# Keys' sums of squares from rounded products, the root last in the rotation, and the heads' buffers cleared by VectorE

## The diff under test

VectorE clears `qT` and the open part of `prob` and makes `fold`, which GpSimd did. For keys 0 to 6, ScalarE makes a rounded copy of the squares (`k_hi`), VectorE the rest (`k_lo`), and TensorE sums both with the rounded block matrix `blk_r`: four rounded products in place of the float32 ones; key 7 keeps the float32 sum. In the rotation the cosine product, the shuffle, the sine product and the sum come first, and the product with the inverse root comes last; ScalarE's logarithm of key m waits for the end of rotation m-1. The low parts of key block 3 and of query block (3, 0) go from GpSimd to VectorE, that of (2, 3) from VectorE to GpSimd. In the heads, `query_scale` comes before `add_groups`.

```diff
@@ -154,7 +154,7 @@
 RAW_SLOT = raw_slots()
 RAW_TURN = [RAW_SLOT[2:n + 1].count(RAW_SLOT[n]) for n in range(BLOCKS)]
 RAW_LAST = {slot: max(n for n in range(BLOCKS) if RAW_SLOT[n] == slot) for slot in set(RAW_SLOT)}
-HEAD_LOW = [AT_KQ["q", 2, 1]] + [AT_KQ["q", i, 3] for i in range(2, PAIRS)]
+HEAD_LOW = [AT_KQ["k", 3], AT_KQ["q", 2, 1], AT_KQ["q", 3, 0]] + [AT_KQ["q", i, 3] for i in range(3, PAIRS)]
 
 
 
@@ -328,6 +328,11 @@
             for j, n in enumerate(("raw_g", "k_square", "r_k", "shuf", "turned_k")))
         assert K_AT + 5 * ROW <= U_FREE
 
+        H_R = at("H_R", [P, KT, NK], F32R, H_AT)
+        blk_r = H_R[:, 0, S // PIECES:Q0]
+        k_hi, k_lo = (H_R[:, j:j + 4, OWN:OWN + NK // 4] for j in (0, 4))
+        assert OWN == Q0 + P and Q0 - S // PIECES == P
+
 
         qsq = at("qsq", [P, GROUPS * P], F32, glu_at)
         off = r_at
@@ -366,6 +371,9 @@
 
         def halves(ap):
             return ap.rearrange("p (h n) -> p h n", h=2)
+
+        def fours(ap):
+            return ap.rearrange("p (a n) -> p a n", a=4)
 
         def two(b):
             return halves(bank(b, 2))[:, :, 0:HK]
@@ -738,11 +746,6 @@
                 if n == B_GATE + 2:
 
                     pool.wait_ge(n_lo, 2 * KT)
-                if n == AT_KQ["q", 1, 3]:
-                    pool.wait_ge(gemm_done, AT_KQ["k", PAIRS - 1] + 1)
-                    pool.memset(qT[:, :, :, :, :].rearrange("p b c g n -> p (b c g n)"), 0.0).then_inc(qt_zero, 1)
-                    pool.memset(prob[:, :, 0:OPEN], 0.0).then_inc(qt_zero, 1)
-                    pool.tensor_tensor(fold[:, :], ident[:, 0:ROWC], ident[:, ROWC:P], ALU.add).then_inc(qt_zero, 1)
                 if n in HEAD_LOW:
                     continue
                 if n in ACT_HI:
@@ -981,11 +984,22 @@
 
 
             def key_stat(m):
-                pe.wait_ge(k_eps, m + 1)
+                if m < PAIRS - 1:
+                    pe.wait_ge(k_eps, 2 * (m + 1))
+                else:
+                    pe.wait_ge(k_eps, 2 * m + 1)
                 if m:
                     pe.wait_ge(k_root, m)
                 else:
                     pe.wait_ge(r_copied, 1)
+                if m < PAIRS - 1:
+                    for squares in (k_hi, k_lo):
+                        for h in range(2):
+                            last = pe.matmul(STAT[:, h, :].rearrange("p (a n) -> p a n", a=2), blk_r,
+                                             squares[:, 2 * h:2 * h + 2, :], start=squares is k_hi,
+                                             stop=squares is k_lo, skip_group_check=True)
+                    last.then_inc(k_stat, 1)
+                    return
                 add_stat(blk[:, :], halves(k_square[:, :]), LAST_STAT if m == PAIRS - 1 else STAT, True, True, k_stat)
 
             def project(pair, j0, j1):
@@ -1003,7 +1017,7 @@
 
             for m in range(PAIRS):
                 if m >= 3:
-                    pe.wait_ge(k_sq, m - 1)
+                    pe.wait_ge(k_sq, 2 * m - 3)
                 else:
 
                     pe.wait_ge(v_ready, TILES + V_BANKS.index(K_ACC[m]) + 2)
@@ -1015,7 +1029,7 @@
                         pe.wait_ge(u1_low, 1)
                         pe.wait_ge(k_sq, 1)
                     project(0, m - 2, m - 1)
-            pe.wait_ge(k_sq, PAIRS - 1)
+            pe.wait_ge(k_sq, 2 * PAIRS - 3)
             project(1, 0, 3)
 
             def turn_queries(pair):
@@ -1553,14 +1567,19 @@
                 acc = two(K_ACC[m])
                 act.wait_ge(gemm_done, AT_KQ["k", m] + 1)
                 if m >= 2:
-                    act.wait_ge(k_step, 4 * (m - 2) + 1)
+                    act.wait_ge(k_step, 4 * (m - 2) + 2)
                 act.activation(halves(gained[m % 2][:, :]), acc, ACT.Copy, scale=vec(V_KG)).then_inc(k_gain, 1)
                 if m:
-                    act.wait_ge(k_stat, m)
+                    act.wait_ge(k_eps, 2 * m)
                 act.activation(halves(k_square[:, :]), acc, ACT.Square).then_inc(k_sq, 1)
 
                 for n in HI_WITH_KEY[m]:
                     weights_hi(n)
+                if m < PAIRS - 1:
+                    act.wait_ge(k_eps, 2 * m + 1)
+                    if m:
+                        act.wait_ge(k_stat, m)
+                    act.activation(k_hi, fours(k_square[:, :]), ACT.Copy).then_inc(k_sq, 1)
                 if m == PAIRS - 2:
                     query(0)
                 if m == PAIRS - 1:
@@ -1571,7 +1590,7 @@
                 root = LAST_ROOT if m == PAIRS - 1 else r_k
                 act.wait_ge(k_stat, m + 1)
                 if 0 < m < PAIRS - 1:
-                    act.wait_ge(k_step, 4 * (m - 1) + 1)
+                    act.wait_ge(k_ready, m)
                 tables(LOG_EXP)
                 act.activation(halves(root[:, :]), LAST_STAT if m == PAIRS - 1 else STAT, ACT.Ln).then_inc(k_log, 1)
                 if m == PAIRS - 1:
@@ -1886,8 +1905,13 @@
             turn = list(range(ROPE // 2, ROPE)) + list(range(ROPE // 2)) + list(range(ROPE, 32))
             def key_eps(m):
 
-                dve.wait_ge(k_sq, m + 1)
+                dve.wait_ge(k_sq, 2 * m + 1)
                 dve.tensor_tensor(k_square[:, :], k_square[:, :], eps_row, ALU.add).then_inc(k_eps, 1)
+
+            def key_low(m):
+
+                dve.wait_ge(k_sq, 2 * (m + 1))
+                dve.tensor_tensor(k_lo, fours(k_square[:, :]), k_hi.bitcast(F32), ALU.subtract).then_inc(k_eps, 1)
 
             half = ROPE // 2
 
@@ -1994,54 +2018,68 @@
                 dve.tensor_tensor(gsin[:, :, to:to + half], by_head(qgain)[:, :, source:source + half],
                                   spread(qcs[:, sine:sine + half], half), ALU.mult).then_inc(rope_set, 1)
 
+            dve.wait_ge(v_high, KT)
+            dve.tensor_copy(blk_r, blk[:, :]).then_inc(rope_set, 1)
             dve.wait_ge(eps_row_set, 1)
             key_eps(0)
+            dve.wait_ge(rope_set, 4)
+            key_low(0)
             def rotate(m, steps=range(5)):
 
+                raw = gained[m % 2][:, :]
                 for step in steps:
                     if step == 0:
                         dve.wait_ge(k_gain, m + 1)
-                        dve.wait_ge(k_root, m + 1)
+                        if m + 1 < PAIRS - 1:
+                            key_eps(m + 1)
+                        dve.tensor_tensor(keys[:, m, :], raw, cos[:, :], ALU.mult).then_inc(k_step, 1)
+                    elif step == 1:
                         if m:
                             dve.wait_ge(k_ready, m)
+                        dve.stream_shuffle(shuf[:, :], raw, turn).then_inc(k_step, 1)
+                    elif step == 2:
+                        dve.wait_ge(k_step, 4 * m + 2)
+                        dve.tensor_tensor(shuf[:, :], shuf[:, :], sin[:, :], ALU.mult).then_inc(k_step, 1)
                         if m + 1 < PAIRS - 1:
-                            key_eps(m + 1)
-                        root = LAST_ROOT if m == PAIRS - 1 else r_k
-                        dve.tensor_tensor(turned_k[:, :], gained[m % 2][:, :], root[:, :], ALU.mult).then_inc(k_step, 1)
-                    elif step == 1:
-                        dve.wait_ge(k_step, 4 * m + 1)
-                        dve.tensor_tensor(keys[:, m, :], turned_k[:, :], cos[:, :], ALU.mult).then_inc(k_step, 1)
-                    elif step == 2:
-                        dve.wait_ge(k_step, 4 * m + 1)
-                        dve.stream_shuffle(shuf[:, :], turned_k[:, :], turn).then_inc(k_step, 1)
+                            key_low(m + 1)
                     elif step == 3:
                         dve.wait_ge(k_step, 4 * m + 3)
-                        dve.tensor_tensor(shuf[:, :], shuf[:, :], sin[:, :], ALU.mult).then_inc(k_step, 1)
+                        dve.tensor_tensor(keys[:, m, :], keys[:, m, :], shuf[:, :], ALU.add).then_inc(k_step, 1)
                     else:
+                        root = LAST_ROOT if m == PAIRS - 1 else r_k
+                        dve.wait_ge(k_root, m + 1)
                         dve.wait_ge(k_step, 4 * m + 4)
-                        dve.tensor_tensor(keys[:, m, :], keys[:, m, :], shuf[:, :], ALU.add).then_inc(k_ready, 1)
+                        dve.tensor_tensor(keys[:, m, :], keys[:, m, :], root[:, :], ALU.mult).then_inc(k_ready, 1)
+
+            def query_weights_low(*block):
+                n = AT_KQ[block]
+                dve.wait_ge(w_hi_act, FIRST_PARTS + ACT_HI.index(n) + 1)
+                dve.tensor_tensor(lo_of(n), raw_of(n), hi_of(n).bitcast(F32), ALU.subtract).then_inc(head_split, 1)
 
             for m in range(PAIRS - 2):
                 rotate(m)
+                if m == 0:
+                    query_weights_low("k", 3)
+            dve.wait_ge(gemm_done, AT_KQ["k", PAIRS - 1] + 1)
+            dve.memset(qT[:, :, :, :, :].rearrange("p b c g n -> p (b c g n)"), 0.0).then_inc(qt_zero, 1)
+            dve.memset(prob[:, :, 0:OPEN], 0.0).then_inc(qt_zero, 1)
```

(16 more changed lines are left out.)

## What the kernel has to compute

```python
# layer 0: convolution mixer, output projection, gated embedding -> h
k_sh, v_sh = jnp.split(rmsnorm(h, kv_norm_g) @ w_kv, 2, axis=-1)
k_sh = rope_partial(rmsnorm(k_sh.reshape(B, S, N_HEADS, HEAD_DIM), k_norm_g), pos)   # HEAD_DIM = 64
# layer 1: q (three groups) and a gate from rmsnorm(h) @ w_in_b; per-head norm, rope;
# dilated attention over k_sh, v_sh for 16 heads; gate; output projection; gated embedding

def rmsnorm(x, g):
    xf = x.astype(jnp.float32)
    y = xf * lax.rsqrt(jnp.mean(xf * xf, axis=-1, keepdims=True) + EPS)
    return (y * g.astype(jnp.float32)).astype(x.dtype)

def rope_partial(x, pos):          # the first 16 of a head's 64 features turn
    x1, x2 = xf[..., :half], xf[..., half:ROPE_DIM]
    out = jnp.concatenate([x1 * cos - x2 * sin, x1 * sin + x2 * cos, xf[..., ROPE_DIM:]], axis=-1)
```

## The kernel as it stood

| | |
|---|---|
| time, median of 3 runs | 985.06 us (984.74 to 985.55) |
| profiled execution | 984.51 us, span 982.7 us |
| granted clock of TensorE | 1.0 on all cores (0.999 on two) |
| TensorE busy | 957.5 us (97%) |
| VectorE busy | 693.2 us (71%) |
| GpSimd busy | 656.6 us (67%) |
| ScalarE busy | 467.8 us (48%) |

### One profiled run, no edit

The page is one execution under the profiler, slowest core; times in us unless marked ns, Lnnn a source line. Parts: engine busy times, 40 slices in busy tenths (PEclk is TensorE's granted clock), DMA queues, the critical chain, the costliest instruction groups (busy, mean ns, idle before and its releaser), DMA issues.

```text
span 982.7 us, 13229 instructions; the slowest of 8 cores (980.0 to 982.7 us)
## 1 busy us (share of the span) xinstructions
PE 957.5 (97%) x5008; PEld 831.6 (85%) x5008; DVE 693.2 (71%) x923; ACT 467.8 (48%) x640; POOL 656.6 (67%) x540
## 2 busy tenths in 40 slices
PE   8999999999999999999999999999999999999997
PEld 7687888788788788999999999999877998777763
DVE  6986999999999999999797111267620075699851
ACT  7565446446446446653684000332230334777732
POOL 2058889889889889986996555279465257887400
PEclk9999999999999999999999999999999999999999
DMA  9413112112112112136666222122131213557371
GB/s 255 127 25 98 44 43 80 44 43 79 43 44 79 44 43 80 51 101 198 193 194 200 86 65 65 43 65 91 51 108 65 65 43 105 171 175 217 106 237 42
DMA packets 35519, 96.04 MB, mean 98 GB/s; under 512 B 3584, under 2 KB 12416, under 8 KB 35456
## 3 DMA queue, kind: packets, MB, share of 16 engines
q1 hardware_dynamic: 32144, 86.74, 29.2%
q10 hardware_dynamic: 3312, 8.46, 2.4%
HBM read 88.89 MB, written 6.29 MB: 97 GB/s over the span
## 4 chain that ended last, share of the span: by engine, by line
PE 50%; DVE 28%; POOL 10%; issue 7%; ACT 4%; DMA 1%; SPq 0%; DVEq 0%; ACTq 0%; POOLq 0%
PE psum L775 36%; DVE psum L1767 15%; PE psum L964 7%; POOL part L674 5%; PE psum L1094 3%; POOL W_lo L637 2%; POOL W_lo L640 2%; DVE prob L1951 2%; PE psum L796 1%; DVE W_lo L2033 1%; ACT W_hi L1174 1%; DMA W_raw<-in_w 1%; DVE Y L1771 1%; DVE XN L1648 1%; DVE R L1674 1%
## 5 line engine op out<-in xcount | busy, mean ns | idle before, releaser
L775 PE MATMUL psum<-U,W_hi 128*128 128x512 f32 (+1 forms) x1528 | 375.8, 368 | 7.0 <-DVE glu L1746 2.9
L1767 DVE SCALAR_TENSOR_TENSOR psum<-glu,vecs,psum 128x720 f32<-128x720 f32 x351 | 341.4, 973 | 19.7 <-issue 7.5
L775 PEld LDWEIGHTS psum<-U,W_hi 128*128 128x128 f32 x1528 | 275.2, 188 | 50.7 <-DVE glu L1746 4.3
L640 POOL TENSOR_TENSOR W_lo<-W_raw,W_hi 128x256 fp32r<-128x256 f32 x232 | 208.1, 928 | 52.9 <-ACT W_hi L1174 50.3
L674 POOL TENSOR_TENSOR part<-part,prod 128x720 f32<-128x720 f32 x112 | 195.7, 1747 | 50.8 <-ACT prod L1268 39.4
L775 PE MATMUL psum<-U,W_lo 128*128 128x512 f32 (+1 forms) x764 | 217.8, 366 | 0.0
L775 PEld LDWEIGHTS psum<-U,W_lo 128*128 128x128 f32 x764 | 139.9, 188 | 19.9
L637 POOL TENSOR_TENSOR W_lo<-W_raw,W_hi 128x1024 fp32r<-128x1024 f32 x44 | 105.9, 2409 | 46.3 <-ACT W_hi L1174 46.3
L1268 ACT ACTIVATE prod<-glu,vecs 128x720 f32<-128x720 f32 x112 | 97.5, 891 | 44.2 <-POOL part L674 44.2
L775 PE MATMUL psum<-UK,W_hi 128*128 128x352 f32 x480 | 107.6, 324 | 0.7 <-issue 0.6
L775 PE MATMUL psum<-UK,W_lo 128*128 128x352 f32 x368 | 89.2, 324 | 0.0
(11 more groups left out here) (231 smaller groups left out, 1435.8 us busy)
## 6 DMA issues: line engine op xcount, KB each, us to landing
W_raw<-in_w SPq DMA_DIRECT2D x110, 512.0 KB, 3.5
W<-in_w SPq DMA_DIRECT2D x15, 512.0 KB, 4.9
H<-in_w SPq DMA_DIRECT2D x13, 512.0 KB, 5.1
z_dram<-TMP ACTq DMA_DIRECT2D x15, 352.0 KB, 2.6
XF<-in_xT SPq DMA_DIRECT2D x7, 512.0 KB, 10.0
H<-in_xkT SPq DMA_DIRECT2D x8, 352.0 KB, 6.7
H<-z_dram ACTq DMA_DIRECT2D x4, 352.0 KB, 5.5
H<-z_dram SPq DMA_DIRECT2D x4, 352.0 KB, 3.6
```

The lines of the kernel that those rows point to most:

```text
L640: last = pool.tensor_tensor(lo_of(n)[:, j, :], raw_of(n)[:, j, :], hi_of(n)[:, j, :].bitcast(F32), ALU.subtract)
L775: last = pe.matmul(acc[:, to:to + n_cols], w[:, n % PARTS, cols], xs, start=start and j == 0, stop=stop and j == 2)
L1767: dve.scalar_tensor_tensor(out=CONV, in0=src, scalar=vec(V_CW + c * TAPS + j), in1=CONV, op0=ALU.mult, op1=ALU.add).then_inc(conv_step, 1)
```

## Expected

The ScalarE-VectorE loop between logarithms was to bound the keys: 3.5 us longer, less 0.5 us for the first sum, +3.0 us, with about 0.6 us back in the heads; forecast 987.5 us, range 983.2 to 990.5.

## Measured

Run time went up by 0.53%.

The changed kernel takes 989.99 us (median of 4 runs, 989.71 to 990.41), beside 984.9 us of the kernel before in the same comparison (median of 4, 983.8 to 985.55). The ratio is 1.0053, 95% interval 1.004 to 1.0065: 5.1 us slower.

What follows compares the result with a forecast made beforehand.

Steps and rivals of the forecast that it cites:

- closes a loop: Keys: the logarithm waits for the previous rotation's last product; six loops take 63.6 us, against 60.1 us before.
- the subtraction: VectorE, per key: making the low part adds about 1.0 us, lengthening the loop from 9.5 to 10.6 us.
- the seventh logarithm comes 3.0 us later: End of the keys: 3.5 us later from six loops, less 0.5 us for the cheaper first sum.
- The sum's price: TensorE, per key: four rounded products take 0.66 us instead of 1.20 us, saving 3.8 us over seven keys.
- The heads were to give back 0.6 us: Heads: about 0.6 us regained, as a query-weight low part TensorE waited for is made earlier on GpSimd.
- The other side: Keys: rotation ends before the next sum, TensorE's 3.8 us come through, 981.3 us; faster by over 0.2% given 0.18.

Runs made afterwards that it cites:

- the moved jobs alone: Changed kernel with float32 sums and the rotation's old order and wait restored, keeping only the jobs moved between engines and query_scale's place; 984.85 us profiled, ratio to before 0.9997.

## Looking back

### Why the prediction was right, and where it was off

- Main cause of the 5.1 us: the logarithm of a key now waits for the last product of the rotation before it, and with a low part to make, VectorE ends that rotation 10.6 to 10.9 us after the previous logarithm. Six such turns took 64.95 us in the three cores that kept the clock and 66.2 us in the others, where the kernel before took 60.1 us. With a second buffer for the root, which removes that wait and nothing else, the kernel took 985.8 us (ratio to before 1.0007, interval 0.9997 to 1.0017) instead of 990.4 us (profiled executions).
- It was forecast that this wait closes a loop through ScalarE and VectorE that is longer than TensorE's turn. Right: VectorE's last product ended the wait for five of the six later logarithms on the slowest core, and for all six in three cores. The direction was right for the reason given. The size was not: 2.4 us were forecast and 5.1 us measured, and 989.99 us lies only 0.5 us inside the range of 983.2 to 990.5 us.
- The loop was put at 9.5 us without the low part and 10.6 us with it. The 9.5 us are right (9.58 us with the float32 sums put back). The term that was mis-sized is the subtraction: 1.0 us was taken from a neighbour of the same shape, measured 1.35 us. (9.53 us and 1.0 us are 10.53 us; the prediction went on with 10.6 us, which makes six turns 0.4 us longer than its terms do and hides a part of the miss.) That neighbour, the addition of eps at 0.89 us, ends before GpSimd starts on the weights' low parts (809.41 and 809.45 us in one turn of the changed kernel); the subtraction runs beside them. The rotation's last sum, 1.30 us in the kernel before, runs beside them too and would have been the nearer neighbour. In the first two turns GpSimd has only four pieces to do and is done before the last product, which then takes 0.90 us instead of 1.24 us, and the turn is 10.6 us; in the later ones it is 10.93 us. Six turns: 64.95 us instead of 63.6 us.
- Not foreseen at all: the fourth turn of 12.2 us in five cores. TensorE waits 2.42 us for a low part of weights which itself hangs on a logarithm two turns back, and its granted clock then is 0.51; 1.2 us more than in the three cores that waited as long at the full clock.
- It was forecast that the seventh logarithm comes 3.0 us later; it came 5.1 us later on the mean of the cores (-0.55 + 5.6), and 5.5 us later in the cores with the slow clock, four of which were the slowest of the eight. The 2.5 us between 3.0 and 5.5 us are the 1.35 us of the longer turns and the 1.2 us of the clock.
- The sum's price was right: 0.65 us for four rounded products where 0.66 us was forecast, and 0.55 us came through at the first sum. The other six sums gave nothing: five or six of the later logarithms waited for VectorE, and the one that waited for TensorE's sum (the fifth, in five cores) had the late weights and the slow clock before it.
- The heads were to give back 0.6 us, as a low part that TensorE waited for was made earlier. In six cores they gave back nothing: from the first head's exponentials to the end it was 125.0 to 125.3 us before and after. In the other two it had been 126.5 us before, which makes 0.4 us on the mean; why those two were longer is open. TensorE's waits in the heads for low parts from VectorE did fall (2.3 to 1.6 us in core 0, 2.2 to 2.0 us in core 1), but one of 1.5 us for a low part from GpSimd came in.
- The other side, a rotation that ends before the next sum so that TensorE's 3.8 us come through (981.3 us), needs more than a logarithm that is free. With the second buffer it was free, and the time was still that of before. There the first and the last distance are 9.17 us (8.94 us before), for TensorE waits for VectorE's low part before the sum. The second is 11.1 to 11.3 us (10.34 us before), for key block 3's low part, which the change moved to VectorE; with the moved jobs alone it was 11.08 us. The third and the fifth are shorter than before (9.6 to 9.8 us for 10.34 us), so there the cheaper sum did come through. But the fourth took it back, 11.8 to 12.0 us without the slow clock for 11.22 us before: it waits for GpSimd's eight pieces, which start from ScalarE's copy and so from the logarithm two turns before, and these take 8.81 us beside VectorE's longer rotation where they took 8.21 us. From the third to the fifth logarithm it is 21.5 to 21.7 us with the second buffer and 21.6 us in the kernel before. Behind the seventh logarithm another 0.4 us go (13.56 us to the first head's exponentials for 13.14 us), where TensorE again waits 0.96 us for GpSimd. TensorE was busy nearly throughout before, yet the loops beside it were nearly as long as its own.

### What to carry to other kernels

Before taking work from the busiest engine, measure the loops that run beside it from one use of a buffer to the next: an engine that is busy almost without a gap may be only tenths of a microsecond longer than the next loop, and a saving that comes through in one turn can be waited away in the next. A reordering that moves the last reader of a shared buffer to the end of a sequence lengthens such a loop by the whole sequence; look for who waits to write that buffer, and consider a second one in the same edit. Price an added instruction by a neighbour that runs at the same moment, beside the same other engines, not only by one of the same shape.

### What the runs showed of the hardware

- VectorE's instructions with two operands in SBUF take longer while GpSimd works: of the same instruction (L2052, 128x704 float32) the execution after GpSimd's low parts takes 0.89 us, and the one beside them 1.24 us; so in all eight cores, two turns of the first kind and four of the second. The product with the cosine, begun at 809.33 us, just before GpSimd's first piece at 809.45 us, still took 0.88 us. Timeline of VectorE, then of GpSimd, core 0 of the changed kernel:

```profile
804.47 0.89 DVE L2052 TENSOR_TENSOR keys<-keys,r_k 128x704 f32<-128x704 f32 x1
...
815.06 1.24 DVE L2052 TENSOR_TENSOR keys<-keys,r_k 128x704 f32<-128x704 f32 x1
```

```profile
798.86 4.76 POOL L648 TENSOR_TENSOR W_lo<-W_raw,W_hi 128x256 fp32r<-128x256 f32 x4 [5.83 <-ACT W_hi L1188]
809.45 8.80 POOL L648 TENSOR_TENSOR W_lo<-W_raw,W_hi 128x256 fp32r<-128x256 f32 x8 [5.83 <-ACT W_hi L1188]
```

  GpSimd had ended at 803.62 us in the first case and worked until 818.25 us in the second. GpSimd is slower as well: eight pieces took 8.8 us beside the longer rotation and 8.2 us in the kernel before. The Trainium skill states this in "SBUF — State Buffer", section "Who interferes with whom": a VectorE instruction with two SBUF inputs contends with a GpSimd instruction that reads SBUF. The trace agrees.
- TensorE's granted clock fell from 2.4 to 1.2 GHz at a gap of 2.42 us in five cores of the changed kernel and not in the other three, whose gap in the same place was as long (2.41 us); at gaps of 1.8 to 2.0 us it fell in three of eight cores with the second root buffer, and in two of eight with the root product first again. The pairs of products behind it started every 0.58 us instead of every 0.33 us until the clock was back. Whether such a gap costs only itself or 1.2 to 1.6 us more is thus not the same from core to core, and the time of the kernel is that of the slowest. What decides it between two cores with the same gap stays open.
